# Standing-weight products: high and low activations as one 512-column operand, sums joined on eviction

### Which function is being tuned?

```python
xn = rmsnorm(x, norm_mix)
z = xn @ w_in                                   # 1024 -> 8 x 1024
bg, cg, xa, q, k, v, ga, gb = split(z, 8)
branch_a = (bg * causal_dwconv(cg * xa, conv_a_w)) @ w_out_a
o = moba_attention(rmsnorm(q), rmsnorm(k), v)   # 8 heads of 128, one causal block
branch_b = o @ w_out_b
x = x + (sigmoid(ga) * branch_a + sigmoid(gb) * branch_b) @ w_o
hn = rmsnorm(x, norm_ffn)
u = causal_dwconv(hn @ w_up, ffn_conv_w) + ffn_conv_b     # 1024 -> 2 x 2816
gate, val = u[..., :D_FF], u[..., D_FF:]
return x + (silu(gate) * val) @ w_down
```

### Which lines change?

The split activations are stored with high and low part side by side for each tile of channels, so that both can stream as one operand of 512 columns. Each feature tile now gets a whole PSUM bank, a unit a pair of banks: the high weights stream both parts (the high product into the left half, one cross term into the right half), the low weights stream the high part alone into the right half. Taking a unit over, ScalarE copies the right halves to SBUF and VectorE adds the left halves to them; where VectorE before multiplied straight from the bank, it now multiplies what was joined. The products that stay token-wise keep their three passes. The first two up units and the broadcast of the row norms are put in another order, so that they fit the banks.

```diff
-        acts = sb("acts", [P, 3, 2, KT, SEQ], F32R)
+        acts = sb("acts", [P, 3, KT, 2, SEQ], F32R)
...
-        banks = [ctx.enter_context(nc.psum_tensor(f"bank{i}", [P, 512], F32)) for i in range(8)]
+        bank_pairs = [ctx.enter_context(nc.psum_tensor(f"bank{i}", [P, 2, 512], F32)) for i in range(4)]
+        banks = [bank_pairs[i // 2][:, i % 2, :] for i in range(8)]
...
+        def feature_banks(n):
+            return bank_pairs[n % 2]
+        def high_part(pair):
+            return pair[:, :, 0:SEQ]
+        def cross_part(pair):
+            return pair[:, :, SEQ:2 * SEQ]
+        up_pairs = bank_pairs[2:4]
...
+            def copy_cross(n, into):                                  # ScalarE
+                act.wait_ge(weights_used, n + 1)
+                act.activation(into, cross_part(feature_banks(n)), ACT.Copy).then_inc(cross_copied, 1)
...
+            def copy_cross_up(u, j):                                  # ScalarE
+                first = isinstance(j, int) and j == 0
+                act.wait_ge(weights_used, U_FFN + 1 + u if first else j * 3 + (U_FFN + u))
+                if not first:
+                    act.wait_ge(up_conv, j * 4 + (2 * u - 2))
+                act.activation(up_sc[:, u, :, :], cross_part(up_pairs[u]), ACT.Copy).then_inc(up_crossed, 1)
...
             with act.Fori(2, PAIRS - 1) as j:
                 split_hi(0, ffn_landed, j * 16 + 16, j * 3 + (U_FFN - 1))
                 silu(1, j * 4 - 1)
                 hidden_hi(j * 2, j * 3 + (U_FFN - 1))
+                copy_cross_up(0, j)
                 split_hi(1, ffn_landed, j * 16 + 16, j * 3 + U_FFN)
                 tap2(0, j)
+                copy_cross_up(1, j)
                 split_hi(2, ffn_landed, j * 16 + 16, j * 3 + (U_FFN + 1))
...
+            def join_cross(n, into):                                  # VectorE
+                dve.wait_ge(cross_copied, n + 1 - U_GA)
+                dve.tensor_tensor(into, high_part(feature_banks(n)), into, ALU.add).then_inc(unit_taken, 1)
...
             for u in range(4):
                 n = U_OUTA + u
                 two = slice(2 * u, 2 * u + 2)
-                dve.wait_ge(weights_used, n + 1)
-                dve.tensor_tensor(u_feat[:, two, :], bank_pair(zb[n % 4]), gates[:, 0, two, :], ALU.mult).then_inc(feat_taken, 1)
-                dve.wait_ge(feat_taken, n + 1 - U_C)
+                join_cross(n, u_feat[:, two, :])
+                dve.wait_ge(unit_taken, n + 1 - U_GA)
+                dve.tensor_tensor(u_feat[:, two, :], u_feat[:, two, :], gates[:, 0, two, :], ALU.mult).then_inc(feat_done, 1)
+                dve.wait_ge(feat_done, n + 1 - U_X)
                 dve.tensor_tensor(br_feat[:, two, :], u_feat[:, two, :], br_feat[:, two, :], ALU.add).then_inc(m_sum, 1)
...
-            def scale_up(u, j):
-                first = isinstance(j, int) and j == 0
-                dve.wait_ge(weights_used, U_FFN + 1 + u if first else j * 3 + (U_FFN + u))
-                for g in range(2):
-                    dve.tensor_tensor(up_sc[:, u, g, :], upb[u][:, g * SEQ:(g + 1) * SEQ], r_row[:],
-                                      ALU.mult).then_inc(up_scaled, 1)
+            def take_up(u, j):
+                dve.wait_ge(up_crossed, j * 2 + (u + 1))
+                dve.tensor_tensor(up_sc[:, u, :, :], high_part(up_pairs[u]), up_sc[:, u, :, :], ALU.add).then_inc(up_taken, 1)
+                dve.wait_ge(up_taken, j * 2 + (u + 1))
+                dve.tensor_tensor(up_sc[:, u, :, :], up_sc[:, u, :, :],
+                                  r_row[:].rearrange("p (a t) -> p a t", a=1).to_broadcast([P, 2, SEQ]),
+                                  ALU.mult).then_inc(up_scaled, 1)
...
-            def feature_tile(slot, a, bank, region, half=None):
+            def feature_tile(slot, a, pair, region, half=None):
+                high, cross = pair[:, a, 0:SEQ], pair[:, a, SEQ:2 * SEQ]
                 for k in range(KT) if half is None else range(4 * half, 4 * half + 4):
-                    last = three_pass(
-                        bank[:, a * SEQ:(a + 1) * SEQ],
-                        lambda h: weights(h, slot)[:, k * 256 + a * P:k * 256 + (a + 1) * P],
-                        lambda h: acts[:, region, h, k, :] if isinstance(region, int) else
-                        acts[:, bass.ds(region, 1), h, k, :].rearrange("p a t -> p (a t)"),
-                        k == 0, k == KT - 1)
+                    if isinstance(region, int):
+                        both, hi = acts[:, region, k, :, :].rearrange("p h t -> p (h t)"), acts[:, region, k, 0, :]
+                    else:
+                        both = acts[:, bass.ds(region, 1), k, :, :].rearrange("p a h t -> p (a h t)")
+                        hi = acts[:, bass.ds(region, 1), k, 0, :].rearrange("p a t -> p (a t)")
+                    tile_cols = slice(k * 256 + a * P, k * 256 + (a + 1) * P)
+                    pe.matmul(pair[:, a, :], w_hi[:, slot, tile_cols], both,
+                              start=k == 0, stop=False)
+                    last = pe.matmul(cross, w_lo[:, slot, tile_cols], hi, start=False, stop=k == KT - 1)
                 return last
...
             def feature_section(i, first_unit, region):
                 for s in range(SLOTS):
                     pe.wait_ge(lo_ready, i * SLOTS + (first_unit + s + 1))
-                    pe.wait_ge(feat_taken, i * SLOTS + (first_unit + s + 1 - U_X))
-                    feature_tile(s, 0, zb[s], region)
-                    feature_tile(s, 1, zb[s], region).then_inc(weights_used, 1)
+                    pe.wait_ge(unit_taken, i * SLOTS + (first_unit + s - 1 - U_GA))
+                    feature_tile(s, 0, feature_banks(s), region)
+                    feature_tile(s, 1, feature_banks(s), region).then_inc(weights_used, 1)
...
-            def up(u, slot, split, scaled):
+            def up(u, slot, split, taken):
                 pe.wait_ge(lo_ready, split)
-                pe.wait_ge(up_scaled, scaled)
-                feature_tile(slot, 0, upb[u], 1)
-                feature_tile(slot, 1, upb[u], 1).then_inc(weights_used, 1)
+                pe.wait_ge(up_taken, taken)
+                feature_tile(slot, 0, up_pairs[u], 1)
+                feature_tile(slot, 1, up_pairs[u], 1).then_inc(weights_used, 1)
```

More of the change, by code:

```diff
@@ L133, in build @@
         tb = banks[4:8]
-        r_ps = {"x": banks[5], "h": banks[7]}
-        upb = banks[4:6]
+        r_ps = {"x": banks[5], "h": banks[0]}
+        def feature_banks(n):
[5 more added lines that the diff above has]
+        up_pairs = bank_pairs[2:4]
         x_landed = [[sem(f"x_landed{t}_{c}") for c in range(2)] for t in range(TT)]
@@ L167, in build @@
         o_hi, branch_split = sem("o_hi"), sem("branch_split")
-        gate_copied, feat_taken = sem("gate_copied"), sem("feat_taken")
+        cross_copied, unit_taken, feat_done = sem("cross_copied"), sem("unit_taken"), sem("feat_done")
         gates_ready, conv_step = sem("gates_ready"), sem("conv_step")
@@ L172, in build @@
         wo_ready = sem("wo_ready")
-        up_scaled, up_tap2, up_tap1, up_conv = sem("up_scaled"), sem("up_tap2"), sem("up_tap1"), sem("up_conv")
+        up_crossed, up_taken, up_scaled = sem("up_crossed"), sem("up_taken"), sem("up_scaled")
+        up_tap2, up_tap1, up_conv = sem("up_tap2"), sem("up_tap1"), sem("up_conv")
         silu_ready, s_product, s_hi, s_ready = sem("silu_ready"), sem("s_product"), sem("s_hi"), sem("s_ready")
         down_ready, out_ready = sem("down_ready"), sem("out_ready")
-        def bank_pair(b):
-            return b[:].rearrange("p (a t) -> p a t", a=2)
         def quarter(q):
@@ L227, in _ @@
                     sp.dma_start(raw[:, s, :], unit_at(i * SLOTS + s)).then_inc(raw_landed[s], 16)
-            sp.wait_ge(feat_taken, U_OUTB - U_C)
+            sp.wait_ge(feat_done, U_OUTB - U_X)
             load_x(0)
@@ L313, in xT_hi_part @@
                 for k in (i,) if i < 2 else (2 * i - 2, 2 * i - 1):
-                    act.activation(acts[:, 1, 0, k, :], xT_feat[:, k, :], ACT.Copy,
+                    act.activation(acts[:, 1, k, 0, :], xT_feat[:, k, :], ACT.Copy,
                                    scale=nm_first[:, k:k + 1]).then_inc(xT_hi, 1)
@@ L331, in qkv_section @@
                         act.wait_ge(xn_ready, 1)
-                        act.activation(acts[:, 2, 0, :, :], xn_feat, ACT.Copy).then_inc(xn_hi, 1)
+                        act.activation(acts[:, 2, :, 0, :], xn_feat, ACT.Copy).then_inc(xn_hi, 1)
                     if not squares and s == 3:
@@ L382, in _ @@
                     take_qkT(u + 1)
-                act.wait_ge(weights_used, n + 1)
-                act.activation(gates[:, u // 4, 2 * (u % 4):2 * (u % 4) + 2, :], bank_pair(zb[n % 4]),
-                               ACT.Copy).then_inc(gate_copied, 1)
+                copy_cross(n, gates[:, u // 4, 2 * (u % 4):2 * (u % 4) + 2, :])
             for n in range(U_C, U_B):
                 split_step(n - 1)
```

(154 more changed lines are left out.)

2 lines of the change are left out of this document (1 added, 1 removed).

### What does the profiler show before the change?

The page is one execution under the profiler, slowest core; times in us unless marked ns, Lnnn a source line. Parts: engine busy times, 40 slices in busy tenths (PEclk is TensorE's granted clock), DMA queues, the critical chain, the costliest instruction groups (busy, mean ns, idle before and its releaser), DMA issues.

```text
span 468.5 us, 8221 instructions
## 1 busy us (share of the span) xinstructions
PE 461.9 (99%) x3230; PEld 432.3 (92%) x3230; DVE 329.2 (70%) x441; ACT 236.4 (50%) x276; POOL 11.9 (3%) x21
## 2 busy tenths in 40 slices
PE   7999999999999999999999999999999999999997
PEld 6788889999999999999999889999999999999995
DVE  4869674676665589666567578987777777776773
ACT  6677754645456343343344337574545545555530
POOL 1000130000000000000000020000000000000000
PEclk9999999999999999999999999999999999999999
DMA  8976745424235444555575255364554555555002
GB/s 253 385 269 225 314 180 179 178 94 157 113 139 215 166 141 187 187 187 219 179 297 197 90 180 180 108 247 184 179 179 179 179 185 186 184 192 199 39 0 90
DMA packets 14563, 84.80 MB, mean 181 GB/s; under 512 B 1616, under 2 KB 2000, under 8 KB 5072
## 3 DMA queue, kind: packets, MB, share of 16 engines
q1 hardware_dynamic: 14544, 84.53, 50.2%
HBM read 83.47 MB, written 1.05 MB: 180 GB/s over the span
## 4 chain that ended last, share of the span: by engine, by line
PE 94%; DVE 2%; DMA 1%; SPq 1%; ACT 1%; issue 0%
PE bank L805 30%; PE bank L807 30%; PE bank L806 30%; DMA raw<-stream 1%; DVE gates L537 1%; SPq L205 1%; PE bank L890 1%; PE bank L917 1%; PE bank L899 1%; DVE qkv L798 1%; PE bank L909 1%; SPq L209 0%; PE bank L901 0%; PE bank L962 0%; ACT gates L322 0%; PE bank L918 0%
## 5 line engine op out<-in xcount | busy, mean ns | idle before, releaser
L805 PE MATMUL bank<-acts,w_hi 128*128 128x256 f32 (+1 forms) x800 | 228.1, 285 | 0.0
L807 PE MATMUL bank<-acts,w_lo 128*128 128x256 f32 (+1 forms) x800 | 226.3, 283 | 0.0
L806 PE MATMUL bank<-acts,w_hi 128*128 128x256 f32 (+1 forms) x800 | 226.3, 283 | 0.0
L498 DVE TENSOR_TENSOR w_lo<-raw,w_hi 128x2048 fp32r<-128x2048 f32 x74 | 169.2, 2290 | 58.8 <-ACT w_hi L292 58.5
L292 ACT ACTIVATE w_hi<-raw 128x2048 fp32r<-128x2048 f32 x74 | 141.6, 1917 | 114.9 <-PE bank L807 104.8
L805 PEld LDWEIGHTS bank<-acts,w_hi 128*128 128x128 f32 x800 | 153.4, 192 | 0.6 <-DVE acts L709 0.2
L806 PEld LDWEIGHTS bank<-acts,w_hi 128*128 128x128 f32 x800 | 153.4, 192 | 0.4
L807 PEld LDWEIGHTS bank<-acts,w_lo 128*128 128x128 f32 x800 | 153.3, 192 | 0.0
L805 PE MATMUL bank<-w_hi,acts 128*128 128x512 f32 x216 | 85.1, 394 | 2.3 <-DVE w_lo L506 2.3
L806 PE MATMUL bank<-w_lo,acts 128*128 128x512 f32 x216 | 84.3, 390 | 0.0
L807 PE MATMUL bank<-w_hi,acts 128*128 128x512 f32 x216 | 84.1, 389 | 0.0
(11 more groups left out here) (100 smaller groups left out, 247.7 us busy)
## 6 DMA issues: line engine op xcount, KB each, us to landing
raw<-stream SPq DMA_DIRECT2D x74, 1024.0 KB, 4.8
raw<-stream SPq DMA_DIRECT2D x12, 256.0 KB, 6.0
x_tok<-x SPq DMA_DIRECT2D x4, 256.0 KB, 6.0
out<-qkv SPq DMA_DIRECT2D x4, 256.0 KB, 2.1
qkv<-xT SPq DMA_DIRECT2D x3, 256.0 KB, 5.6
qkv<-norm_ffn SPq DMA_DIRECT2D x1, 512.0 KB, 6.9
qkv<-xT SPq DMA_DIRECT2D x1, 132.0 KB, 2.4
qkv<-xT SPq DMA_DIRECT2D x1, 128.0 KB, 3.4
```

The lines of the kernel that those rows point to most:

```text
L498: dve.tensor_tensor(w_lo[:, slot, :], raw[:, slot, :], w_hi[:, slot, :].bitcast(F32), ALU.subtract).then_inc(lo_ready, 1)
L805: pe.matmul(out_, st(0), mv(0), start=start, stop=False)
L806: pe.matmul(out_, st(0), mv(1), start=False, stop=False)
L807: return pe.matmul(out_, st(1), mv(0), start=False, stop=stop)
```

### How long did it take before?

| what | value |
| --- | --- |
| time, median of 3 | 472.09 us |
| the profiled execution's own time | 470.58 us |
| its span in the profile | 468.5 us |
| TensorE matmul busy | 461.9 us (99%), 3230 instructions |
| TensorE weight load busy | 432.3 us (92%), 3230 instructions |
| VectorE busy | 329.2 us (70%) |
| ScalarE busy | 236.4 us (50%) |
| DMA | 84.80 MB, mean 181 GB/s |
| granted TensorE clock | 1.0 of full speed |
| chain that ended last | PE 94%, DVE 2%, DMA 1%, SPq 1%, ACT 1% |

### Did it help?

Faster: a run takes 1.1% less time than it did.

The changed kernel takes 466.74 us (median of 4 runs, 466.03 to 467.62) against 472.01 us of the kernel before: ratio 0.989, 95% interval 0.9868 to 0.9911. That is 5.3 us faster, where 9.1 us (463.0 us) had been forecast; the time lies 0.7 us above the stated range. The profiled execution took 467.0 us with a span of 464.9 us.

The account below looks back on a forecast made before the run. TensorE was taken to bound the kernel: 800 triples saving 11.9 ns each make 9.5 us, so 462.6 us; an exposed chain of half a microsecond brings 463.0 us, range 460.5 to 466.0.

Parts of the forecast that it names:

- TensorE bounds the kernel: Pair loop and feature sections: TensorE busy in every microsecond, so the number of products and their start distances set the end.
- a wide and a narrow product cost the sum of what each costs among its own kind: Feature products: 347.8 ns replace 359.7 ns for each of 800 triples on the path, saving 9.5 us.
- copies and additions are free: Eviction per unit: ScalarE copy 0.63 us, VectorE addition 0.69 us, on engines with room; VectorE about 1.1 us more a pair.
- a chain is exposed only ahead of the w_o product: Where merged sums go straight into the next product: an exposed chain of half a microsecond, expected only there.
- The rival: 50 units and tiles: waiting for copy and addition two units back, 0.3 us each, 477 us; slower overall had 0.04.
- a wide product that starts sooner after a narrow one: Feature products: a 512-column product starting sooner after a 256-column one than after its own kind; larger gain, no size given.

### Why was the prediction right in direction and wrong in size?

The prediction said faster, by 9.1 us, and it was 5.3 us. Wide stands here for a product of 512 columns, narrow for one of 256, and a couple is one of each. Point by point:

- That TensorE bounds the kernel, and that only its products and their distances count, held. After the change it is busy for 40.00 of 40 us in the FFN loop, and the time between starts of feature products fell from 289.9 to 284.5 us, by 5.4 us, which accounts for the gain.
- That a wide and a narrow product cost the sum of what each costs among its own kind, 227.9 + 119.9 = 347.8 ns, was the step that failed. Taking turns, nearly all couples take 353 ns: the wide one costs 233 to 241 ns, the narrow one 113 to 120. Over 800 couples this gave 5.4 us instead of the 9.5 us of the forecast. **This is the main cause of the outcome**: 800 products are gone with their fixed cost, and that is the gain; but wide and narrow products in turns fall into a rhythm that takes back more than 40% of what was forecast.
- That the order of widths is at fault, and not the wide product itself or a wait for the bank, changes of the order showed. With all eight wide products of a tile ahead of its eight narrow ones a couple took 349 ns and the kernel 464.6 us. With wide, narrow, narrow, wide it took 348 ns and 463.71 us. In time only the second of these is clear of the changed kernel (ratio to before 0.979 to 0.9859, against 0.9868 to 0.9911); the first rests on the distances. With the narrow products adding to the other bank the kernel took 465.49 us, and couples that alternate in full ran in some tiles at 353 ns and in others at 347, though no neighbours wrote the same bank. The orders also differ in how often high weights follow low ones; with three narrow products they take turns too, and all stay 120 ns apart.
- What makes 353 ns out of 347 stays open. The same two lines ran at 347 ns a couple in 12 of 707 stretches of the changed kernel, and after the same three narrow products tiles ran at 353 ns in one place and at 347 in another; so the products directly ahead do not decide alone.
- That copies and additions are free held, within the interval: with three narrow products again, but the changed banks, copies and additions, the kernel took 471.51 us, ratio to before 1.000 (0.9977 to 1.0023). VectorE went from 30.21 to 33.76 us of 40 in the loop of the changed kernel, and outside the chain told next TensorE waited there for no addition.
- That a chain is exposed only ahead of the w_o product held: the product there started 0.31 us late; half a microsecond had been forecast.
- The rival, TensorE waiting for the eviction (taking the sums out of PSUM) two units back, with 477 us, did not come: the list of TensorE's waits names no eviction of a feature unit, and in the FFN loop it is busy without a gap.

The trace of the kernel before held a sign. Where wide products follow narrow ones, the first seven are 231 ns apart and the rest 226; the forecast used one mean over both. It named a wide product that starts sooner after a narrow one as the way to a larger gain, and did not ask for the opposite.

On TensorE's distances the Trainium skill, page "TensorE: Matmul & The Clock Gate", section "Back-to-back issue gap", says that in a stream of loads and products the spacing is set by both together. With a load for each product these traces have 120 ns for 256 columns; the share of the load is not shown, as no run leaves the loads out. The sustained figure of that section of the Trainium skill for 512 columns, about 131 ns, is not what is measured here, 226 ns, and the measurement stands.

### What carries over to other kernels?

The cost of a product in a series is the distance of starts in that series; a mean from a run of equal products need not hold where two widths take turns, so look at the border of the two in the trace you have. Where TensorE is the bound, fewer and wider products pay even with a copy and an addition more on engines with room. Of two orders of the same products, try the one that keeps equal widths side by side: here a couple took 348 or 349 ns that way, and 353 ns in strict turns.

### What did the runs show of the hardware?

- Alternating products of 512 and 256 columns have two steady rhythms: 233, 117, 241, 120, 236, 113 ns (353 for a couple) and 230, 117 ns (347). The same two lines showed both in one execution of the changed kernel, the short one in 12 of 707 stretches.
- After 256-column products, 512-column products take about six to settle: 233, 236, 228, 233, 231, 227 ns, then 226 to 227 (eight wide ones ahead of eight narrow ones). After a wait of TensorE, with no narrow product near, they settle in the same way: 337, 236, 228, 232, 231, then 227 (kernel before). From the first narrow one behind a row of wide ones to the next start it is 113 ns instead of 120.
